# Hybrid mixer and MoE kernel in split precision: passes ordered by weight half, output blocks by tile, and a 512-wide gate and up product

## What was changed

The passes of a unit are put in the order high x high, low x high, high x low over all of its depth blocks, and TensorE waits for the high half of the weights before the first two and for the low half before the third. `u_hi` and `u_lo` become two halves of one tensor, so that in the dense layer's gate and up products one matmul with 512 moving columns gives both passes with high weights, in two halves of a PSUM bank; ScalarE then copies one half out, VectorE adds the other to it, and each product uses one fixed pair of banks. The last two units of each mixer's output projection are multiplied together, one output block at a time. The norm's split goes by single depth blocks, in banks in turn, with the high part waited for alone where the order allows it. On VectorE some splits and the expert layer's routing arithmetic stand at other places, and the pairs of split buffers are assigned and freed differently where the stages meet.

```diff
@@ -95,8 +95,8 @@
         w_lo = [sb(f"w_lo{i}", [P, UNIT], F32R) for i in range(SPLIT + 1)]
         resid = sb("resid", [P, TT, D])
         xn = sb("xn", [P, TT, D])
-        u_hi = sb("u_hi", [P, KD, S], F32R)
-        u_lo = sb("u_lo", [P, KD, S], F32R)
+        u_both = sb("u_both", [P, KD, 2, S], F32R)
+        u_hi, u_lo = u_both[:, :, 0, :], u_both[:, :, 1, :]
...
@@ -316,16 +318,17 @@
             for base in (MIX0, MIX1):
                 if 0 <= n - base < MIX_UNITS + OUT_UNITS:
                     return (1, 2, 0, SPLIT)[(n - base) % (SPLIT + 1)]
-            return n % SPLIT
+            return (n + (2 if n >= MOE0 else 0)) % SPLIT
 
         def pair_free(n):
 
             for base in (MIX0, MIX1):
-                if SPLIT <= n - base < MIX_UNITS + OUT_UNITS:
+                if SPLIT <= n - base < MIX_UNITS + OUT_UNITS + SPLIT:
                     return n - SPLIT
             return n - SPLIT + 1
 
...
+        xT_of = lambda k: ps[:, 4 + k % 4, k // 4 * S:k // 4 * S + S]
...
@@ -575,12 +578,12 @@
             def norm_hi(m, l, which):
 
                 act.wait_ge(pcol_s, 1)
-                for b in range(4):
-                    act.wait_ge(xT_ps, 4 * m + b + 1)
-                    for k in (2 * b, 2 * b + 1):
-                        ins = a.activation(u_hi[:, k, :], ps[:, 4 + b, (k % 2) * S:(k % 2) * S + S], ACT.Copy,
-                                           scale=pc(l, which, k))
-                    ins.then_inc(u_hi_s, 1)
+                for k in range(KD):
+                    if k < 4:
+                        act.wait_ge(xT_ps, 4 * m + k + 1)
+                    else:
+                        act.wait_ge(u_lo_s, KD * m + k - 3)
+                    a.activation(u_hi[:, k, :], xT_of(k), ACT.Copy, scale=pc(l, which, k)).then_inc(u_hi_s, 1)
...
@@ -701,18 +704,27 @@
 
             def ffn_step(n, par, i, extra, turns, has_down):
 
-                hi(n + 2, extra, turns)
-                act.wait_ge(used, extra + n + 1)
+                def copy_half(out, bank, unit, done):
+                    act.wait_ge(used, extra + (unit + 1))
+                    a.copy(out.rearrange("p (c s) -> p c s", c=2), ps[:, bank:bank + 2, S:2 * S]).then_inc(done, 1)
+
                 if has_down:
                     act.wait_ge(hid_s, i)
-                a.activation(silu_s[:, par, :], ps[:, par, :], ACT.Silu).then_inc(silu_done, 1)
+                copy_half(silu_s[:, par, :], 0, n, gate_copy)
+                hi(n + 2, extra, turns)
+                act.wait_ge(gate_sum, i + 1)
+                a.activation(silu_s[:, par, :], silu_s[:, par, :], ACT.Silu).then_inc(silu_done, 1)
+                if not has_down:
+                    hi(n + 3, extra, turns)
+                copy_half(hid[:, par, :], 2, n + 1, up_copy)
                 if has_down:
                     hi(n + 3, extra, turns)
                 act.wait_ge(hid_s, i + 2)
                 if has_down:
                     act.wait_ge(used, extra + n)
                 a.copy(hid_hi[:, par, :], hid[:, par, :]).then_inc(hT_hi, 1)
-                hi(n + (4 if has_down else 3), extra, turns)
+                if has_down:
+                    hi(n + 4, extra, turns)
...
@@ -832,12 +844,10 @@
 
             def norm_lo(m, l, which):
 
-                for b in range(4):
-                    dve.wait_ge(u_hi_s, 4 * m + b + 1)
-                    for k in (2 * b, 2 * b + 1):
-                        ins = v.scalar_tensor_tensor(u_lo[:, k, :], ps[:, 4 + b, (k % 2) * S:(k % 2) * S + S],
-                                                     pc(l, which, k), u_hi[:, k, :].bitcast(F32), ALU.mult, ALU.subtract)
-                    ins.then_inc(u_lo_s, 1)
+                for k in range(KD):
+                    dve.wait_ge(u_hi_s, KD * m + k + 1)
+                    v.scalar_tensor_tensor(u_lo[:, k, :], xT_of(k), pc(l, which, k),
+                                           u_hi[:, k, :].bitcast(F32), ALU.mult, ALU.subtract).then_inc(u_lo_s, 1)
...
@@ -866,11 +876,14 @@
                 add(0, 1)
                 dve.wait_ge(acc_part, 2 * m)
                 add(1, 0)
-                dve.wait_ge(resid_ready, 4 * m - 1)
-                norm_tile(m, 0)
+                if m % 2:
+                    dve.wait_ge(resid_ready, 4 * m - 1)
+                    norm_tile(m, 0)
                 dve.wait_ge(used, last_unit + 1)
                 add(1, 1)
                 dve.wait_ge(resid_ready, 4 * m)
+                if m % 2 == 0:
+                    norm_tile(m, 0)
                 norm_tile(m, 1)
 
             def mixer(l, base):
@@ -1049,6 +1062,7 @@
                         r = resid[:, t, h * BANK:(h + 1) * BANK]
                         ins = v.scalar_tensor_tensor(r, ps[:, 4 + 2 * t + h, :], rstd_rg[:, t:t + 1], r, ALU.mult, ALU.add)
                 own(ins)
+                lo(base + 17)
                 add_and_norm(2 * l + 1, base + 15, 0)
...
@@ -1057,21 +1071,30 @@
             dve.wait_ge(pcol_s, 1)
             mixer(0, MIX0)
             norm_lo(1, 0, "ffn")
-            lo(FFN0 + 1)
             dve.sem_inc(hid_s, 1)
 
             def ffn_step(n, par, i, extra, has_down):
 
+                def add_halves(out, bank, copied, done):
+                    dve.wait_ge(copied, i + 1)
+                    out = out.rearrange("p (c s) -> p c s", c=2)
+                    v.tensor_tensor(out, ps[:, bank:bank + 2, 0:S], out, ALU.add).then_inc(done, 1)
+
+                add_halves(silu_s[:, par, :], 0, gate_copy, gate_sum)
                 lo(n + 2, extra)
-                dve.wait_ge(used, extra + (n + 2))
+                if not has_down:
+                    lo(n + 3, extra)
+                add_halves(hid[:, par, :], 2, up_copy, up_sum)
                 dve.wait_ge(silu_done, i + 1)
-                v.tensor_tensor(hid[:, par, :], silu_s[:, par, :], ps[:, 2 + par, :], ALU.mult).then_inc(hid_s, 1)
+                dve.wait_ge(up_sum, i + 1)
+                v.tensor_tensor(hid[:, par, :], silu_s[:, par, :], hid[:, par, :], ALU.mult).then_inc(hid_s, 1)
                 if has_down:
                     lo(n + 3, extra)
                 dve.wait_ge(hT_hi, i + 1)
                 v.tensor_tensor(hid_lo[:, par, :], hid[:, par, :], hid_hi[:, par, :].bitcast(F32),
                                 ALU.subtract).then_inc(hT_lo, 1)
-                lo(n + (4 if has_down else 3), extra)
+                if has_down:
+                    lo(n + 4, extra)
...
@@ -1108,7 +1131,6 @@
             own(ins)
             v.tensor_tensor(chosen, hot1, hot2, ALU.add).then_inc(chosen_s, 1)
             dve.wait_ge(chosen_s, 1)
-            lo(MOE0 + 1)
...
@@ -1208,16 +1237,16 @@
                 l_(6)
                 if first == MOE0:
                     gate_weights()
-                    rows_of_tokens()
                 l_(7)
                 hT(0)
                 l_(8)
+                if first == MOE0:
+                    rows_of_tokens()
                 l_(9)
                 mult(first + 7, 1)
                 l_(10)
                 if first == MOE0:
-                    pick_rows(0)
-                    rows_of_others()
+                    rows_of_tokens_2()
                 l_(11)
 
                 def block(i, x6):
@@ -1229,7 +1258,17 @@
                     mult(first + 13, i, x6)
                     l_(16, x6)
 
-                with dve.Fori(2, FB - 1) as i:
+                if first == MOE0:
+                    block(2, 0)
+                    pick_rows(0)
+                    l_(17)
+                    block(3, 6)
+                    rows_of_others()
+                    l_(17, 6)
...
@@ -1319,12 +1362,15 @@
                 if m == 3:
                     keep_warm(3, 6)
                 for k in range(KD):
-                    if k % 2 == 0:
-                        pe.wait_ge(u_lo_s, 4 * m + k // 2 + 1)
                     c = small_at(which) + k * E
-                    ins = triple(ps[:, 3, 0:S], lambda a: u_[a][:, k, :],
-                                 lambda a: (small_hi, small_lo)[a][:, c:c + P], k == 0, k == KD - 1, False)
-                ins.then_inc(small_ps, 1)
+                    pe.wait_ge(u_hi_s, KD * m + k + 1)
+                    T.matmul(ps[:, 3, 0:S], small_hi[:, c:c + P], u_hi[:, k, :], start=k == 0, stop=False)
+                    T.matmul(ps[:, 3, 0:S], small_lo[:, c:c + P], u_hi[:, k, :], start=False, stop=False)
+                    if k > 0:
+                        pe.wait_ge(u_lo_s, KD * m + k)
+                        T.matmul(ps[:, 3, 0:S], small_hi[:, c - E:c - E + P], u_lo[:, k - 1, :], start=False, stop=False)
+                pe.wait_ge(u_lo_s, KD * (m + 1))
...
@@ -1336,19 +1382,41 @@
             def by_column(n, bank, extra=0, norm=None, by_half=False):
 
 
+                w = split(n, KD)
                 if by_half:
...
-                        ins = triple(ps[:, bank, c * S:(c + 1) * S], lambda a: u_[a][:, k, :],
```

(196 more changed lines are left out.)

3 lines of the change are left out of this document (2 added, 1 removed).

## What the kernel has to compute

```python
def swiglu(x, w_gate, w_up, w_down):
    return (jax.nn.silu(x @ w_gate) * (x @ w_up)) @ w_down
...
def reference(x, norm_mix_g, w_in, ml_b_if, ml_norm_g, rg_conv_w, rg_conv_b, rg_w_a, rg_b_a,
              rg_w_x, rg_b_x, rg_lam, rg_norm_g, w_out, norm_ffn_g, ffn_w_gate, ffn_w_up,
              ffn_w_down, moe_w_router, moe_w_gate, moe_w_up, moe_w_down, norm_final_g):
    h = x
    for l in range(DEPTH):
        h = h + hybrid_mixer(rmsnorm(h, norm_mix_g[l]), w_in[l], ml_b_if[l], ml_norm_g[l],
                             rg_conv_w[l], rg_conv_b[l], rg_w_a[l], rg_b_a[l], rg_w_x[l],
                             rg_b_x[l], rg_lam[l], rg_norm_g[l], w_out[l])
        u = rmsnorm(h, norm_ffn_g[l])
        j = l // 2
        if l % 2 == 0:
            h = h + swiglu(u, ffn_w_gate[j], ffn_w_up[j], ffn_w_down[j])
        else:
            h = h + moe_swiglu(u, moe_w_router[j], moe_w_gate[j], moe_w_up[j], moe_w_down[j])
    return rmsnorm(h, norm_final_g)
```

## Baseline

| | |
|---|---|
| Time, median of 3 runs | 1421.88 us (1421.21 to 1422.11) |
| Time of the profiled execution | 1419.19 us |
| Its span in the trace | 1417.6 us |
| TensorE busy (matmul) | 1389.2 us, 98% |
| VectorE busy | 1144.1 us, 81% |
| ScalarE busy | 952.4 us, 67% |
| Share of TensorE in the chain that ended last | 90% |
| Mean rate of the DMA queues | 309 GB/s |

### One profiled run, no edit

The page is one execution under the profiler, slowest core; times in us unless marked ns, Lnnn a source line. Parts: engine busy times, 40 slices in busy tenths (PEclk is TensorE's granted clock), DMA queues, the critical chain, the costliest instruction groups (busy, mean ns, idle before and its releaser), DMA issues.

```text
span 1417.6 us, 20440 instructions
## 1 busy us (share of the span) xinstructions
PE 1389.2 (98%) x7498; PEld 1197.6 (84%) x7498; DVE 1144.1 (81%) x941; ACT 952.4 (67%) x821; POOL 62.8 (4%) x79
## 2 busy tenths in 40 slices
PE   8999999999998999999999999999999999999996
PEld 8998999989997788888888888888888888888885
DVE  6885544447776988988988988898898898889887
ACT  6574433445755677777777777777787777777775
POOL 2001000000000200000000000000000000002000
PEclk9999999999999999999999999999999999999999
DMA  9845556555235899999999999999999999999992
GB/s 264 278 123 202 186 193 187 191 163 179 90 135 200 305 357 397 395 394 383 357 394 387 345 395 392 373 373 396 375 368 394 388 357 391 392 370 371 393 395 116
DMA packets 210232, 437.48 MB, mean 309 GB/s; under 512 B 10792, under 2 KB 58000, under 8 KB 210192
## 3 DMA queue, kind: packets, MB, share of 16 engines
q1 hardware_dynamic: 205776, 423.28, 82.4%
q0 software_dynamic: 4416, 13.65, 2.7%
HBM read 429.03 MB, written 7.87 MB: 308 GB/s over the span
## 4 chain that ended last, share of the span: by engine, by line
PE 90%; DVE 6%; ACT 2%; issue 1%; DMA 1%; SPq 0%; ACTq 0%; DVEq 0%
PE ps L1283 86%; DVE w_lo L824 2%; PE ps L1604 2%; DVE xn L939 1%; ACT xn L569 1%; DMA raw<-in_w_in 1%; PE ps L1560 0%; DVE u_lo L838 0%; DVE xn L831 0%; DVE sml L850 0%; PE ps L1551 0%; PE ps L1423 0%; ACT w_hi L545 0%; PE ps L1459 0%; PE ps L1433 0%
## 5 line engine op out<-in xcount | busy, mean ns | idle before, releaser
L824 DVE TENSOR_TENSOR w_lo<-raw,w_hi 128x2048 fp32r<-128x2048 f32 x397 | 907.9, 2290 | 137.6 <-ACT w_hi L545 136.5
L545 ACT CAST w_hi<-raw 128x2048 fp32r<-128x2048 f32 x397 | 759.2, 1915 | 214.8 <-PE ps L1283 199.6
L1283 PE MATMUL ps<-w_hi,u_hi 128*128 128x512 f32 (+1 forms) x1056 | 404.5, 383 | 3.3 <-DVE w_lo L824 2.2
L1283 PE MATMUL ps<-w_lo,u_hi 128*128 128x512 f32 (+1 forms) x1056 | 398.4, 377 | 0.0
L1283 PE MATMUL ps<-w_hi,u_lo 128*128 128x512 f32 (+1 forms) x1056 | 397.6, 377 | 0.0
L1283 PE MATMUL ps<-w_hi 128*128 128x512 f32 x1072 | 331.9, 391 | 0.0
L1283 PEld LDWEIGHTS ps<-w_hi,u_hi 128*128 128x128 f32 x1056 | 198.8, 188 | 41.2 <-DVE w_lo L824 5.4
L1283 PEld LDWEIGHTS ps<-w_hi 128*128 128x128 f32 x1072 | 199.4, 188 | 40.2
L1283 PEld LDWEIGHTS ps<-w_lo,u_hi 128*128 128x128 f32 x1056 | 198.7, 188 | 37.6
L1283 PEld LDWEIGHTS ps<-w_hi,u_lo 128*128 128x128 f32 x1056 | 199.0, 188 | 35.0
L1283 PE MATMUL ps<-w_lo,w_hi 128*128 128x512 f32 x536 | 208.7, 389 | 0.0
(11 more groups left out here) (287 smaller groups left out, 750.2 us busy)
## 6 DMA issues: line engine op xcount, KB each, us to landing
raw<-in_moe_w_up SPq DMA_DIRECT2D x112, 1024.0 KB, 8.3
raw<-in_moe_w_down SPq DMA_DIRECT2D x111, 1024.0 KB, 7.6
raw<-in_moe_w_gate SPq DMA_DIRECT2D x110, 1024.0 KB, 7.8
raw<-in_w_in SPq DMA_DIRECT2D x24, 1024.0 KB, 7.2
raw<-in_ffn_w_gate SPq DMA_DIRECT2D x11, 1024.0 KB, 5.6
raw<-in_ffn_w_up SPq DMA_DIRECT2D x11, 1024.0 KB, 5.6
raw<-in_ffn_w_down SPq DMA_DIRECT2D x11, 1024.0 KB, 4.9
raw<-in_w_out SPq DMA_DIRECT2D x8, 1024.0 KB, 4.9
```

The costliest lines, as they stand in the source:

```text
L545: a.copy(w_hi[pair(n)][:, :], raw[raw_of(n)][:, :]).then_inc(hi_done, 1)
L824: v.tensor_tensor(w_lo[pair(n)][:, :], raw[raw_of(n)][:, :], w_hi[pair(n)][:, :].bitcast(F32), ALU.subtract).then_inc(lo_done, 1)
L1283: ins = T.matmul(out_ap, lhsT, rhs, start=first and n == 0, stop=final and n == PASSES - 1)
```

## Timing with the edit

The edit hardly moved the run time (-0.45%).

| | before | after |
|---|---|---|
| Time, median | 1421.45 us (1420.48 to 1422.11, 5 runs) | 1415.02 us (1414.18 to 1415.12, 5 runs) |
| Profiled execution, its span | 1419.19 us, 1417.6 us | 1415.07 us, 1413.5 us |
| TensorE busy, matmuls | 1389.2 us, 7498 | 1384.6 us, 7146 |
| VectorE busy | 1144.1 us | 1160.2 us |
| ScalarE busy | 952.4 us | 963.1 us |

The ratio is 0.9955 with a 95% interval of 0.9944 to 0.9965: 6.4 us faster, a little less than half of the 13.4 us of the forecast. The profiled execution of the kernel before was a quick one, so the two traces are only 4.1 us apart.

A forecast was written before the change was run, and what follows sets the result against it. The prediction took TensorE, busy for 98% of the span, to bound the kernel. Savings of 4.6 us (dense layer), 7 us (stage boundaries) and 2 us (short stalls) made about 13.5 us: 1408.5 us, between 1400 and 1417.

The forecast's parts named there:

- 2 us for short stalls: Mixers and first expert item: fewer short stalls, partly from the routing arithmetic on VectorE, give another 2 us.
- The wide gate and up products: Dense layer: a gate or up unit takes 5.55 us instead of 5.76; 22 units save 4.6 us.
- The stage boundaries: Three boundaries of 2 us and the first norm's 1 us give 7 us, by estimate.
- Waiting for each half alone: Expert layer, 951 us: PE isn't waiting for low weight halves there, so the finer wait gains nothing.
- the sum of 13.5 us: Whole kernel: wide products, stage boundaries and short stalls together save about 13.5 us, giving 1408.5 us.
- The strongest other side: Every unit, 417 counted: the second wait breaks the pipeline by 0.1 us, adding 42 us, so 1450 us.

## Afterwards

### Why the prediction was right in its direction and wrong in its size

**The cause of what was measured.** The change gained about 13 us and lost 7 to 9 of them at one place, so that 6.4 us were left (1421.45 to 1415.02 us). The place is the first expert item (the expert layer works through eight groups of 128 rows, called items): the arithmetic that gives each token its row was moved on VectorE from the first units of the item to its middle blocks, and the rows of the second item, which hang on it through 35 us of GpSimd work and DMAs, came after TensorE was ready for them. TensorE stood 6.86 us, from 549.02 to 555.88, and then ran at about half its clock for 4.8 us, which cost 2 us more. With that arithmetic finished one block (16.8 us) earlier and nothing else changed, the kernel took 1407.4 us, 13 to 14 us less than before (ratio 0.9907, 0.9890 to 0.9924); with the arithmetic where it had been, 1408.7 us; and the kernel before with only this move took 1426.3 us against 1421.4.

**The step that failed.** The forecast counted the moved routing arithmetic only as a gain, as part of 2 us for short stalls, and did not ask who waits for its result: it put the cost of moving it at nothing, without a reason. The trace of before had it: GpSimd waited 47.4 us for the row numbers and began its first store at 482.84; the gather was issued at 506.21, and its rows landed 7.1 us later, at 513.3; TensorE transposed them at 560.84. So the slack was 560.8 - 513.3 = 47.5 us. Against the item's first product, the move set the first store back from 31.8 to 78.9 us, by 47.1; TensorE came to the item's end 2.8 us sooner (after 106.9 us, not 109.8); and the way from the first store to the landed rows took 34.9 us where it had taken 30.5. These make 54.3 us, 6.8 more than the slack, and the stand was 6.86. By the trace of before alone the move of two to three blocks of 16.8 us, 34 to 50 us, was already as large as the slack.

The Trainium skill, in DMA: Bandwidth & Descriptors, under "Anatomy of one DMA — SWDGE (gpsimd) path", gives about 2 us of fixed cost for such a DMA, most of it the target's receipt. The chain of this case shows 11.7, 5.2 and 7.3 us for its three links, beside weight loads that kept the DMA engines busy (share 0.94 to 1.08), and these decide. By the page's fixed cost alone three links would be an estimate of 6 us, and the rows would have seemed to be in time.

**The wide gate and up products: right.** Forecast: 4.6 us, from 0.120 us for 256 columns and 0.227 for 512, with the copies and sums beside it free. A unit took 5.57 us instead of 5.76, which is 4.2 us over 22 units, and without the wide products the changed kernel took 1419.7 us against 1415.0, so 4.7 us, from runs that spread by 6 us.

**The stage boundaries: right in kind, too large.** Forecast: 7 us from four norms. By the marks of the traces the changed kernel is 9.0 us ahead at the first expert product, and 4.2 of them belong to the wide products (22 units, 0.19 us each): 4.8 us are left for all boundaries and for the short stalls of both mixers. Such a lead is good to 1 or 2 us only, as three kernels that don't differ up to that product have it at 442.1, 442.5 and 443.9 us. At the end of the first mixer the distance from the last product to the next shrank from 7.0 to 5.0 us, as forecast, but the last product came 0.5 us later. At the start of the second mixer the lead grew from 5.5 to 7.3 us. At its end next to nothing was gained up to the norm's transposes, where the lead was 7.6 us, and 1.4 between these and the first expert product. No run took a boundary out alone, so which part of their change fell short stays open.

**Waiting for each half alone: wrong, and hidden by another error.** The forecast held that it gains nothing in the expert layer, since products followed each other evenly across one unit's start. That row was true for its place and not for the first item, where TensorE of the kernel before stood 1.49 and 0.72 us for low halves. With the rows in time, putting the wait for the low half back in front of each unit cost about 5 us (1407.4 to 1413.0, give or take 3): 3.8 us of the trace in the first item, where loads land late after the scattered stores, and 0.17 us in each item from the third on. A part of this is in the 2 us that the forecast had for short stalls. The boundaries, short by 2 us or more, and the finer waits, which were counted too low, cancel in part. So it was partly luck that the sum of 13.5 us is near the 13 to 14 us measured without the stand.

**The strongest other side: not seen.** A second wait in each unit that breaks the pipeline by 0.1 us would have cost some 40 us (the kernel has 401 units, 32 in the mixers, 33 in the dense layer and 336 in the expert layer, and not 417). From the first of eight products with high weights to the first of the four with low ones, across the second wait, it is 1.81 us in the expert layer, 0.226 us for each product as without such a wait.

**The clock.** The granted clock was 1.00 before the stand, fell in it (0.82 on its mean), and was 0.53 on the mean of the 4.8 us after it, with TensorE busy again: the lower of its two levels, 1.2 GHz, for most of that stretch. The eight transposes took 1.97 us where they take 1.04 at 2.4 GHz. The Trainium skill, in TensorE: Matmul & The Clock Gate, under "What's actually happening", has the array at 1.2 GHz when it has been idle and at 2.4 GHz when it has been busy; the trace agrees. From the transposes of the second item's rows to those of the third it was 120.7 us where later items took 118.6: the slow stretch cost 2.1 us on top of the stand.

### What to carry to other kernels

When a change moves small work to a later place because its own engine has more room there, follow its result to the last reader, through other engines' queues and DMAs, and compare the move with the slack at that reader; a long wait of GpSimd that costs nothing today is the start of a path, not a free engine. A stand of TensorE costs its length and then the stretch at the lower clock, here 6.9 and 2.1 us. That an engine doesn't wait at a steady place says nothing on the place where loads come late: look at the disturbed stretches before calling a finer wait worthless.

### What the runs showed of the hardware beyond that

Beside the four indirect stores of 128 token numbers each, the weight loads slow down far beyond the stores' bytes. Stretches of the changed kernel, then of the one with the row numbers one block earlier (us; granted clock; DMA share; GB/s):

```profile
520.00:530.00 10.00, 1.00 1.08 369
530.00:540.00 10.00, 1.00 0.94 202
540.00:550.00 10.00, 1.00 1.01 357
```

```profile
504.00:514.00 10.00, 1.00 1.03 378
514.00:524.00 10.00, 1.00 0.98 208
524.00:534.00 10.00, 1.00 0.95 348
```

In both, the rate falls to about 205 GB/s in the ten microseconds that begin 9 to 10 us after the first store (520.97 and 504.54), while the share of busy DMA time stays at 0.94 to 0.98. The dip moved by a block, as the stores did. The routing arithmetic on VectorE ended just before the stores in both and moved too, but late low halves, which hold loads back, would leave the DMA engines idle, and they weren't. In the kernel before both can be seen, one after the other: 113 GB/s at a busy share of 0.46 from 480 to 490 us, as no load was issued between 475.8 and 487.0, and then 240 GB/s at 0.97 from 490 to 500, behind its stores at 482.84 to 490.29. No run left the stores out, so that the dip is theirs isn't shown beyond this, and whether their small elements, their order in the queues or the memory behind them makes it was not tried. With the wait for both halves put back in front of each unit, the load that came late was under way in this dip: 15.5 us from its issue at 512.85 to its landing, where such loads take 8.0 at the median.
